# Splitting a gather of expert rows into two transfers, and reordering the last four

### What does this kernel compute?

```python
def peer_ffn(hn, w_q, sub_keys, u, v):
    ...
        top_s, pos = lax.top_k(cand, PEER_TOPK)
        eidx = jnp.take_along_axis(cidx, pos, axis=-1)
        g = jax.nn.softmax(top_s, axis=-1)
        u_sel = u[eidx]
        v_sel = v[eidx]
        a = jax.nn.gelu(jnp.einsum('btd,bthkd->bthk', hb, u_sel).astype(jnp.float32), approximate=False)
        return jnp.einsum('bthk,bthkd->btd', (g * a).astype(hb.dtype), v_sel)
```

### What was edited?

The table `uv`, in which the rows of u and v of an expert stand side by side, becomes two tables, `u` and `v`. Each pick is fetched by two indirect DMAs of 128 rows of 4 KB instead of one of 128 rows of 8 KB, into the same places of the same buffers, each with semaphores of its own. The dot waits for u alone; TensorE waits for v itself. For picks 0 to 61 the order is u, v of each pick; for the last two it is u of 62, u of 63, v of 62, v of 63.

```diff
@@ run_tensor
         if j == 0:
 
             pe.wait_ge(sem["h_roots"], 1)
+        pe.wait_ge(sem["v_loaded"][j % NUV], 16 * (j // NUV + 1))
         rows = gather_buffer(mem, j)
@@ run_gpsimd
+    def gather(name, j):
+
+        cols = slice(0, D) if name == "u" else slice(D, 2 * D)
+        pool.indirect_dma_start(out=gather_buffer(mem, j)[:, cols], out_offset=None, in_=io[name],
+                                in_offset=bass.IndirectOffsetOnAxis(ap=mem["expert"][:, j:j + 1], axis=0)
+                                ).then_inc(sem[f"{name}_loaded"][j % NUV], 16)
+
     half = TOPK // 2
     for j in range(PICKS):
...
-        pool.indirect_dma_start(out=gather_buffer(mem, j), out_offset=None, in_=io["uv"],
-                                in_offset=bass.IndirectOffsetOnAxis(ap=mem["expert"][:, j:j + 1], axis=0)
-                                ).then_inc(sem["rows_loaded"][j % NUV], 16)
+        gather("u", j)
+        if j < PICKS - 2:
+            gather("v", j)
+    for j in (PICKS - 2, PICKS - 1):
+        gather("v", j)
@@ run_vector
     def dot(j):
-        dve.wait_ge(sem["rows_loaded"][j % NUV], 16 * (j // NUV + 1))
+        dve.wait_ge(sem["u_loaded"][j % NUV], 16 * (j // NUV + 1))
@@ build
-    sem["rows_loaded"] = [nc.alloc_semaphore(f"rows_loaded{i}") for i in range(NUV)]
+    for name in "uv":
+        sem[f"{name}_loaded"] = [nc.alloc_semaphore(f"{name}_loaded{i}") for i in range(NUV)]
@@ kernel
-        "uv": np.concatenate([arr(peer_u)[0], arr(peer_v)[0]], axis=1),
+        "u": arr(peer_u)[0],
+        "v": arr(peer_v)[0],
```

### What does the profiler show before the change?

The page is one execution under the profiler, slowest core; times in us unless marked ns, Lnnn a source line. Parts: engine busy times, 40 slices in busy tenths (PEclk is TensorE's granted clock), DMA queues, the critical chain, the costliest instruction groups (busy, mean ns, idle before and its releaser), DMA issues.

```text
span 364.5 us, 2982 instructions; the slowest of 8 cores (361.0 to 364.5 us)
## 1 busy us (share of the span) xinstructions
PE 260.0 (71%) x1044; PEld 94.4 (26%) x1044; DVE 166.7 (46%) x452; ACT 56.8 (16%) x147; POOL 101.5 (28%) x119
## 2 busy tenths in 40 slices
PE   6899989999999897817755652736642756566665
PEld 2554544465434234504100010100100100000001
DVE  1313133332000311988744469944579645544443
ACT  3114201151032001112100030100300100300000
POOL 0499100000000000553754341253420653331000
PEclk9699999999999999978855565695655855655556
DMA  7999999999999999999999999999999999999970
GB/s 192 326 331 334 339 331 336 343 328 347 343 333 354 338 321 352 333 337 342 347 342 330 346 330 350 337 327 337 345 339 342 343 334 336 343 337 327 350 263 31
DMA packets 13818, 118.43 MB, mean 325 GB/s; under 512 B 1542, under 2 KB 1542, under 8 KB 2316
## 3 DMA queue, kind: packets, MB, share of 16 engines
q0 software_dynamic: 9216, 67.11, 54.1%
q1 hardware_dynamic: 4588, 51.13, 42.1%
HBM read 117.98 MB, written 0.26 MB: 324 GB/s over the span
## 4 chain that ended last, share of the span: by engine, by line
DMA 47%; PE 36%; DVE 8%; issue 5%; POOL 3%; ACT 1%; POOLq 0%; DVEq 0%
DMA ring<-in_uv,expert 38%; PE bank L207 8%; DMA ring<-in_w 7%; PE bank L435 6%; PE bank L191 6%; PE bank L176 4%; POOL ring L666 3%; PE bank L180 2%; PE bank L158 2%; PE bank L148 2%; DMA xh<-in_xh 2%; PE bank L389 1%; PE bank L281 1%; DVE memnT L687 1%; PE bank L197 1%
## 5 line engine op out<-in xcount | busy, mean ns | idle before, releaser
L435 PE MATMUL bank<-ring,select 128*64 128x512 f32 x256 | 108.3, 964 | 81.5 <-DVE select L923 81.5
L915 DVE CUSTOM_DVE_ANT_0 ring<-ring,hn 128x1024 f32<-128x1024 f32 x64 | 78.4, 1226 | 69.5 <-DMA ring<-in_uv,expert 69.3
L666 POOL DMA_INDIRECT ring<-in_uv,expert x64 | 75.1, 1174 | 104.5 <-PE bank L435 91.5
L435 PEld LDWEIGHTS bank<-ring,select 128*64 128x64 f32 x256 | 19.5, 192 | 168.8 <-DVE select L923 162.7
L600 ACT ACTIVATE gelu<-dot 128x1 f32<-128x1 f32 x64 | 12.9, 203 | 164.5 <-DVE dot L915 164.5
L640 POOL CAST early_number<-where 128x4 f32<-128x4 uint32 x1 | 0.2, 189 | 108.6 <-DVE early_first L880 108.6
L207 PE MATMUL bank<-ring,memnT 128*128 128x512 f32 x64 | 28.4, 597 | 1.0 <-DVE memnT L687 1.0
L191 PE MATMUL bank<-ring,xs 128*64 128x512 f32 x96 | 21.9, 598 | 0.1
L923 DVE TENSOR_SCALAR select<-consts,gelu,share 128x64 f32<-128x64 f32 x64 | 20.3, 317 | 1.4 <-ACT gelu L600 1.2
L389 PE MATMUL bank<-ring,hgT 128*64 128x256 f32 x128 | 15.3, 394 | 2.7 <-DMA ring<-in_w 2.7
L207 PEld LDWEIGHTS bank<-ring,memnT 128*128 128x128 f32 x64 | 11.9, 190 | 15.2 <-issue 13.8
(11 more groups left out here) (194 smaller groups left out, 233.6 us busy)
## 6 DMA issues: line engine op xcount, KB each, us to landing
ring<-in_w SPq DMA_DIRECT2D x21, 2048.0 KB, 26.8
ring<-in_w SPq DMA_DIRECT2D x2, 1024.0 KB, 11.8
mem<-in_mem SPq DMA_DIRECT2D x1, 1024.0 KB, 21.1
keysT<-in_keysT SPq DMA_DIRECT2D x1, 1024.0 KB, 31.5
ring<-in_uv,expert POOLq DMA_INDIRECT x64, 29.8
xh<-in_xh SPq DMA_DIRECT2D x1, 768.0 KB, 6.6
ffn_row<-in_ffn_row SPq DMA_DIRECT2D x1, 512.0 KB, 24.9
bias<-in_bias SPq DMA_DIRECT2D x1, 384.0 KB, 27.9
```

What stands on the lines that cost most here:

```text
L435: last = pe.matmul(bank[7][half * T:(half + 1) * T, :], mem["select"][:, j % NSEL, :], rows[:, D + half * HALF:D + (half + 1) * HALF], sta ...
L666: pool.indirect_dma_start(out=gather_buffer(mem, j), out_offset=None, in_=io["uv"], in_offset=bass.IndirectOffsetOnAxis(ap=mem["expert"][: ...
L915: dve.tensor_tensor_reduce(out=u, in0=u, in1=mem["hn"], scale=1.0, scalar=0.0, op0=ALU.mult, op1=ALU.add, accum_out=mem["dot"][:, j:j + 1] ...
```

### How fast was the old version?

| | before |
|---|---|
| time, median of 3 runs | 384.71 us (371.85 to 386.64) |
| the profiled execution | 366.29 us, span 364.5 us on the slowest core (361.0 to 364.5) |
| busy: TensorE, VectorE, GpSimd, ScalarE | 71%, 46%, 28%, 16% of the span |
| DMA queue of GpSimd (the gathers) | 9216 packets, 67.11 MB, 54.1% of 16 engines' span |
| DMA queue of SyncE (weights, inputs) | 4588 packets, 51.13 MB, 42.1% |
| HBM read | 117.98 MB, 324 GB/s over the span |
| issue of a gather to its landing | 13.8 / 29.8 / 32.4 us (least, median, most) |

### What was predicted before the run?

The DMA engines were taken to set the pace in the last 200 us, at 338 to 340 GB/s. Saving 1.9 us and adding 0.5 for packets gave -1.4 us: 383 us predicted, between 367 and 389.

### Faster or slower?

New time over old: 1.0357, so slower.

| | before | after |
|---|---|---|
| time, median of 7 runs | 383.57 us (369.36 to 388.35) | 388.66 us (381.56 to 400.44) |
| ratio after / before, 95% interval | | 1.0357 [1.031, 1.0403] |
| the profiled execution | 366.29 us, span 364.5 | 381.56 us, span 379.8 |
| spans of the cores | 361.0 to 364.5 us | 369.9 to 379.8 us |
| busy GpSimd | 28% | 43% |

The change makes the kernel 3.6% slower.

What follows compares the result with a forecast made beforehand.

Steps and rivals of the forecast that it cites:

- The step that failed: Gather stream, last 200 us: bytes stay the same, so it should end where it ends now, near 356.9 us.
- an allowance of 0.5 us for twice as many packets: Gather stream: 0.5 us added to the time for twice as many packets.
- The saving at the end: Behind the last bytes: last u's dot done before last v, TensorE ends near 359.5 instead of 361.36, saving about 1.9 us.
- its last three picks at 354.1 us: TensorE's queue at the end: 5.36 us for three picks, the first beginning near 354.1, ending near 359.5.
- The strongest rival: Gathers: issues stretched to 1.4 us, a pick 3.34 us, GpSimd sets the pace; 14 us slower; over 2% slower 0.16.

### Why was the prediction wrong?

The forecast was 1.4 us less, within 2%, with GpSimd's issue rate as the main risk. The kernel became 3.6% slower, ratio 1.0357 [1.031, 1.0403]. The main cause is the stream of gathers: it got slower by where the rows lie and by twice as many packets, each worth about 4.5 of the 9.2 us that the median core lost.

**The step that failed** is that the bytes stay the same, so that the stream of gathers ends where it ended, with an allowance of 0.5 us for twice as many packets. It had two holes of about the same size.

- **Where the rows lie.** In one table of 8 KB rows, u and v of an expert are neighbours. With two tables of 64 MB, one index addresses both halves. On one chip, the median core took 361.6 us before and 370.8 with the change. With both tables stacked in one tensor, so that v lies exactly 64 MB behind u, it took 370.6; with a single row of 4 KB put between the halves 366.0, with the same transfers, packets and order. So the round distance alone costs 4.6 us there, and with u and v of an expert side by side again in one table the loss shrinks as much, to 366.2 us on another chip; that is half of the 9.2 us. That the two tensors of the change lie a round distance apart too is inferred from the same time and the same end, not seen. The round distance does not slow the mean packet (197 ns in both). It lets some of the 16 DMA engines fall behind: at the end of the stream the engines stand idle for 7.4 us in the mean while the last ones finish, and 2.9 with the row between. A pick counts as landed only when all 16 engines have brought their part, since the kernel waits for 16 counts, so the slowest engine sets the dots, the free buffers and the end. The Trainium skill, in "DMA: Bandwidth & Descriptors", section "Why a DMA increments its semaphore by 16 and not by 1", says the same of the semaphore: up to 16 engines finish independently, and only the full count means that all data is there. The Trainium skill has on the same page, in "Latency and other measured facts", that copies whose rows lie a large power of two apart lose bandwidth, and that a padding of 4 KB restores it, with an inferred mechanism in the memory channels. This case agrees on the remedy, for the distance between two gathers: 370.6 us becomes 366.0, though the loss shows in engines that lag and not in the mean packet. Which part of the memory is shared no run here shows.
- **What a packet costs.** In the median a gather packet of 8 KB takes 309 ns, one of 4 KB 159, and a completion, the packet of 4 bytes that ends an engine's part of a transfer, 9 ns; packets of 64 and 512 bytes, added in two trials, took 11 and 27. All five fit 9 ns for each packet and 37 ns for each 1,000 bytes. Splitting adds 9 ns for each 8 KB and one completion for each engine and pick, 64 x (8 x 9 + 9) ns = 5.2 us of work for each engine, ten times the allowance; measured were 5.7 us, 202.7 instead of 197.0, in the kernel with both tables in one. It can't hide, since the engines always have work through most of the gathers (DMA share 1.00). In that kernel, with u and v back in one table of alternating rows, only packets and transfers are doubled and the last transfers reordered; its ratio was 1.0115 [1.0077, 1.0153]. Of this the transfers have a small part: with 64 transfers of 16 rows of 64 bytes added to the kernel before, so with as many transfers as the change but one small packet for each engine and pick, the gather stage took 204.3 us against 203.4. The rest is put down to the data packets by the sum above; no run doubled the packets alone. Adding transfers of 128 rows of 64 bytes did not, since the eight rows of an engine went as one packet of 512 bytes. The Trainium skill, in the same page under "Why small descriptors are slow (HBM only)", names a fixed overhead of about 3 cycles for each packet, beside one cycle for each 32 bytes. Here 4096 more bytes take 150 ns, so by that page an estimate of a cycle is 1.2 ns and of the overhead 3.5 ns; 9 ns were measured, and the measurement decides.

**The saving at the end was right in size and wrong in its cause.** The forecast was 1.9 us, because both last u rows are ahead of both v rows. From the last gather packet to the end of the store it took 4.6 us instead of 6.2 in the mean of the cores, so 1.6 us. But with the order u, v, u, v kept to the end it took 4.6 us as well, and the median core 370.6 us, against 370.8 with the change on another chip: the reorder saves nothing that can be measured. Nor is all of it the split's: in the kernel with one table, where the engines finish together and the reorder is kept, it took 5.1 us, so 1.1 us are saved. The forecast also let TensorE begin its last three picks at 354.1 us, 2.8 before the last bytes, without saying from which row; on the slowest core it began 1.9 before them.

**The strongest rival, GpSimd's issues setting the pace, did not happen.** Two issues a pick were put at 2.88 us against a stream of 3.09. They took 2 x (1.06 + 0.27) = 2.66 us, and GpSimd still waited 29.7 us for buffers, while the DMA share stayed at 1.00. The kernel with one table has the same two issues a pick and its median core took 366.2 us, against 370.8 with the change. The time came out on the side of this rival, but for another reason.

**Left open:** the first gather packet came 2.5 us later in the trace after than in the one before. With two tables and plain order on another chip it started at 151.4 us, with one table at 150.7; so most of the 2.5 us belongs to the two executions and not to the change.

### What carries over to other kernels?

When the DMA engines are busy all the time, price a split by the packet, from the median durations in the trace (here 2 x 159 against 309 ns, and 9 ns a completion), before counting what an earlier arrival may save. When one index addresses two tables, don't let them lie a round power of two apart (64 MB is the one distance tried here): alternate their rows or put one row between them. Look at how a stream ends: a DMA share that fades over 15 us instead of some 6 says that single engines lag behind.

### What did the hardware show that I had not expected?

- One row of 4 KB between two tables of 64 MB moved the kernel by 4.6 us (the median core from 370.6 to 366.0 us), without changing the mean duration of a packet.
- Most packets take nearly the least time of their size, though the core moves 319 to 340 GB/s: the median is 309 ns for 8 KB (least 307) and 159 for 4 KB (least 156), and the means of 384 and 199 ns come from the minority that is held up. So a fixed cost of each packet shows in the time, though the stream looks limited by bandwidth.
- An engine's eight gathered rows of 64 bytes went as one packet of 512 bytes (27 ns in the median), so many short rows need not mean many packets: with 16 and with 128 rows a pick the queue had the same 11264 packets.
- GpSimd's closing instruction took 10.5 us in the kernel with the transfers of 16 rows and held the end of the span back.
